# Retention's first head built beside the mLSTM's last norm, the first row fetch signalled by a GpSimd copy, softmax sums moved ahead of the last tile

**Trace summary.** How to read it: one execution, slowest core, us unless ns; L and a number is a source line. 1 busy time by engine, 2 the same in 40 slices (tenths; PEclk the granted TensorE clock), 3 DMA queues, 4 the chain that set the end, 5 groups by cost and what they waited for, 6 DMA issues and landing times. The chain is left out here.

```text
span 2076.5 us, 24216 instructions
## 1 busy us (share of the span) xinstructions
PE 1934.4 (93%) x9130; PEld 1260.0 (61%) x9130; DVE 1412.7 (68%) x1509; ACT 1071.9 (52%) x959; POOL 498.2 (24%) x194
## 2 busy tenths in 40 slices
PE   5999999889599999999994999999689999999998
PEld 3777755467366666666662777676556666666664
DVE  4736235543788888888984553364578888888986
ACT  3350222321477777676763222352257777776764
POOL 1000000000124343333312220000016353545452
PEclk9999976889799999999996999899789999999999
DMA  5211220014599999999974122243569999999993
GB/s 176 82 55 68 84 82 14 0 42 152 198 372 377 392 381 387 381 387 378 388 293 148 41 81 82 80 145 114 205 221 374 390 376 391 376 394 377 389 381 135
DMA packets 151811, 487.37 MB, mean 235 GB/s; under 512 B 17060, under 2 KB 25764, under 8 KB 151752
## 3 DMA queue, kind: packets, MB, share of 16 engines
q1 hardware_dynamic: 137168, 452.13, 57.6%
q0 software_dynamic: 7168, 17.32, 3.8%
q10 hardware_dynamic: 7416, 17.12, 2.4%
HBM read 467.56 MB, written 17.30 MB: 233 GB/s over the span
## 5 line engine op out<-in xcount | busy, mean ns | idle before, releaser
L660 DVE TENSOR_TENSOR ring_r<-ring,arena_r 128x4096 fp32r<-128x4096 f32 x190 | 832.3, 4421 | 0.2
L578 PE MATMUL bank<-arena_r 128*66 128x512 f32 x3072 | 759.0, 394 | 0.4 <-DVE arena_r L687 0.4
L655 ACT ACTIVATE arena_r<-ring 128x4096 fp32r<-128x4096 f32 x192 | 692.6, 3625 | 37.8 <-PE bank L578 25.6
L578 PEld LDWEIGHTS bank<-arena_r 128*66 128x66 f32 x3072 | 418.2, 137 | 284.9 <-issue 3.5
L578 PE MATMUL bank<-ring_r,arena_r 128*66 128x512 f32 x1536 | 396.9, 394 | 0.0
L578 PEld LDWEIGHTS bank<-ring_r,arena_r 128*66 128x66 f32 x1536 | 204.9, 137 | 132.2 <-DVE ring_r L660 0.4
L159 PE MATMUL bank<-ring_r 128*128 128x512 f32 x896 | 216.9, 393 | 0.0
L159 PEld LDWEIGHTS bank<-ring_r 128*128 128x128 f32 x896 | 166.0, 188 | 35.4
L789 POOL DMA_INDIRECT out_h<-arena,small x16 | 88.0, 5498 | 289.1 <-ACT arena L711 289.1
L777 POOL DMA_INDIRECT arena<-h_normed,small x32 | 127.8, 3993 | 28.8 <-POOL small L774 28.8
L159 PE MATMUL bank<-ring_r,arena_r 128*128 128x512 f32 (+1 forms) x488 | 118.6, 401 | 7.3 <-DVE small_r L966 4.8
(11 more groups left out here) (278 smaller groups left out, 1693.2 us busy)
## 6 DMA issues: line engine op xcount, KB each, us to landing
ring<-in_expert_w_gate SPq DMA_DIRECT2D x64, 2048.0 KB, 11.0
ring<-in_expert_w_up SPq DMA_DIRECT2D x64, 2048.0 KB, 11.5
ring<-in_expert_w_down SPq DMA_DIRECT2D x64, 2048.0 KB, 10.3
ring<-in_even_w_in SPq DMA_DIRECT2D x8, 2048.0 KB, 9.2
ring<-in_odd_w_in SPq DMA_DIRECT2D x6, 2048.0 KB, 8.8
uT<-in_rpb_tiles SPq DMA_DIRECT2D x14, 512.0 KB, 3.8
ring<-in_even_w_out SPq DMA_DIRECT2D x2, 2048.0 KB, 8.3
arena<-h_mid ACTq DMA_DIRECT2D x8, 512.0 KB, 5.4
```

Of the source, the lines that this page charges most:

```text
L578: ins = pe.matmul(bank[banks[half]][0:CAP, :], high(lhs[a_](4 * rows + k)), high(w(k)), start=(rows == 0 and (a_, b_, k) == (0, 0, 0)), st ...
L655: act.activation(high(self.wh[self.HIGH_OF[j]]), ring[:, s], ACT.Copy).then_inc(self.w_hi, 1)
L660: dve.tensor_tensor(high(ring[:, s]), ring[:, s], part(self.wh[self.HIGH_OF[j]]), ALU.subtract).then_inc(self.w_lo, 1)
```

**Old kernel.**

| | us |
|---|---|
| median of 3 executions | 2077.73 |
| lowest, highest | 2074.61, 2082.77 |
| the profiled execution, its own time | 2078.99 |
| its span | 2076.5 |
| PE busy | 1934.4 (93%) |
| DVE busy | 1412.7 (68%) |
| ACT busy | 1071.9 (52%) |
| POOL busy | 498.2 (24%) |

**Computes.**

```python
# layer 0: four mLSTM heads, four retention heads (both directions), concatenated
m_out = sigmoid(mo) * rms_norm(h_m, m_norm_g)
# retention, written out: for each head and direction,
#   out[q] = sum_k (q . k) * exp(log_gamma * distance(q, k)) * v[k],  k on that direction's side
r_out = silu(rg) * rms_norm(h_r, r_norm_g)
h = h + concatenate([m_out, r_out]) @ w_out

# every layer: experts choose tokens
u = rms_norm(h, ffn_norm_g)
aff = softmax(u @ w_router, axis=-1)               # 528 x 16
gate, idx = top_k(swapaxes(aff, 1, 2), 66)         # 66 tokens for each expert
xs = u[idx]
hdn = silu(xs @ w_gate[e]) * (xs @ w_up[e])
h = h.at[idx].add((hdn @ w_down[e]) * gate)
```

**Modification.** Three edits. The tables of retention's first head are made by ACT once the mLSTM's last product is there, ahead of the last squares; DVE does that head's weights (`weigh(0)`) between combining the last mLSTM head and applying its norm; and the fence between mLSTM and retention is gone on all four engines. One scratch tile (`Em2`) moves to another place. In the expert selection, the softmax of the first two views is finished before the logits of the last tile are waited for. The semaphore that follows the first row fetch is raised by a small GpSimd copy instead of by GpSimd's queue.

```diff
--- before.py
+++ after.py
@@ -459,33 +459,33 @@
 
             def select_dve(self, dve, step):
                 dve.wait_ge(self.consts_in, 32)
-                for n, t0, t1 in self.VIEWS:
-                    w = t1 - t0
-                    dve.wait_ge(self.logits, 2 * self.l + (2 if t1 == NT else 1))
+                def shift(n, t0, t1):
                     lg = self.logits_of(n, t0, t1)
                     step(dve.tensor_reduce(self.stat[0:n, t0:t1], lg, AX.X, ALU.max))
-                    ins = dve.tensor_tensor(self.aff[0:n, t0:t1], lg,
-                                            self.stat[0:n, t0:t1].unsqueeze(2).broadcast_to([n, w, NE]), ALU.subtract)
-                    if t0:
-                        ins.then_inc(self.sub, 1)
-                    else:
-                        step(ins)
-                    if t1 == NT - 1:
-                        dve.memset(self.affW[:, :, :], 0.0)
-                        step(dve.memset(self.work, -1.0))
-                for i, (n, t0, t1) in enumerate(self.VIEWS):
+                    return dve.tensor_tensor(self.aff[0:n, t0:t1], lg,
+                                             self.stat[0:n, t0:t1].unsqueeze(2).broadcast_to([n, t1 - t0, NE]), ALU.subtract)
+
+                def scale(n, t0, t1):
                     w = t1 - t0
-                    dve.wait_ge(self.exp, 3 * self.l + i + 1)
                     step(dve.tensor_reduce(self.stat[0:n, 5 + t0:5 + t1], self.aff[0:n, t0:t1], AX.X, ALU.add))
                     step(dve.reciprocal(self.stat[0:n, 10 + t0:10 + t1], self.stat[0:n, 5 + t0:5 + t1]))
                     x, r = self.aff[0:n, t0:t1], self.stat[0:n, 10 + t0:10 + t1]
-                    ins = dve.tensor_tensor(self.affW[0:n, t0:t1].rearrange("p t (z e) -> p t z e", e=NE)[:, :, 0:3:2],
-                                            x.unsqueeze(2).broadcast_to([n, w, 2, NE]),
-                                            r.unsqueeze(2).unsqueeze(3).broadcast_to([n, w, 2, NE]), ALU.mult)
-                    if t1 == NT:
-                        ins.then_inc(self.aff_ready, 1)
-                    else:
-                        step(ins)
+                    return dve.tensor_tensor(self.affW[0:n, t0:t1].rearrange("p t (z e) -> p t z e", e=NE)[:, :, 0:3:2],
+                                             x.unsqueeze(2).broadcast_to([n, w, 2, NE]),
+                                             r.unsqueeze(2).unsqueeze(3).broadcast_to([n, w, 2, NE]), ALU.mult)
+
+                dve.wait_ge(self.logits, 2 * self.l + 1)
+                step(shift(*self.VIEWS[0]))
+                shift(*self.VIEWS[1]).then_inc(self.sub, 1)
+                dve.memset(self.affW[:, :, :], 0.0)
+                step(dve.memset(self.work, -1.0))
+                dve.wait_ge(self.exp, 3 * self.l + 2)
+                step(scale(*self.VIEWS[0]))
+                step(scale(*self.VIEWS[1]))
+                dve.wait_ge(self.logits, 2 * self.l + 2)
+                shift(*self.VIEWS[2]).then_inc(self.sub, 1)
+                dve.wait_ge(self.exp, 3 * self.l + 3)
+                scale(*self.VIEWS[2]).then_inc(self.aff_ready, 1)
 
                 dve.wait_ge(self.affT, self.once)
                 dve.tensor_copy(self.work[0:NE, 0:NM], bank[0][0:NE, 0:NM])
@@ -1279,6 +1279,7 @@
                         ret.consts(act)
                     if d and h:
                         self.squares(act, h - 1)
+                ret.act_first(act)
                 self.squares(act, NH - 1)
 
             def squares(self, act, h):
@@ -1363,6 +1364,8 @@
                         self.norm.dve_apply(dve, h - 1)
                 take(2 * NH - 1)
                 combine(2 * NH - 1)
+                dve.wait_ge(ret.consts_in, 80)
+                ret.weigh(dve, step, 0)
                 self.norm.dve_mean(dve, NH - 1)
                 self.norm.dve_apply(dve, NH - 1)
 
@@ -1393,7 +1396,7 @@
                 dm = uflat[0:NM, 8 * T - NR:8 * T]
                 self.dm = [dm, dm[:, ::-1]]
                 self.meta_distances = dm
-                self.Em2 = ar(EV["rows"] + 768, NR)[0:NM]
+                self.Em2 = ar(EV["tmp"], NR)[0:NM]
                 self.norm = HeadNorm(1, EVT["sgr"])
 
             def consts(self, act):
@@ -1449,16 +1452,23 @@
                         pe.wait_ge(self.msd, 1)
                     pe.matmul(bank[bk][0:NM, o:o + HD], self.mm[:, h], v(0, NM), start=True, stop=True).then_inc(self.oprod, 1)
 
+            def act_table(self, act, h):
+                act.activation(self.E[:, 384:896], self.DF, ACT.Exp, scale=self.lg(0, h))
+                act.activation(self.E[:, 0:384], self.DB[:, 0:384], ACT.Exp, scale=self.lg(1, h))
+                act.activation(self.ED, self.DB[:, 384:512], ACT.Exp, scale=self.lg(1, h))
+                act.activation(self.Em, self.dm[0], ACT.Exp, scale=self.lg(0, h, NM))
+                act.activation(self.Em2, self.dm[1], ACT.Exp, scale=self.lg(1, h, NM)).then_inc(self.table, 1)
+
+            def act_first(self, act):
+                act.wait_ge(self.consts_in, 80)
+                act.wait_ge(mlstm.oprod, 2 * NH)
+                self.act_table(act, 0)
+
             def act(self, act, step):
-                act.wait_ge(self.consts_in, 80)
                 for h in range(NH):
                     if h:
                         act.wait_ge(self.sd, h)
-                    act.activation(self.E[:, 384:896], self.DF, ACT.Exp, scale=self.lg(0, h))
-                    act.activation(self.E[:, 0:384], self.DB[:, 0:384], ACT.Exp, scale=self.lg(1, h))
-                    act.activation(self.ED, self.DB[:, 384:512], ACT.Exp, scale=self.lg(1, h))
-                    act.activation(self.Em, self.dm[0], ACT.Exp, scale=self.lg(0, h, NM))
-                    act.activation(self.Em2, self.dm[1], ACT.Exp, scale=self.lg(1, h, NM)).then_inc(self.table, 1)
+                        self.act_table(act, h)
                     if h == 0:
                         for i in range(NH):
                             for d in range(2):
@@ -1473,25 +1483,23 @@
                 act.wait_ge(self.comb, NH)
                 self.norm.act(act, NH - 1)
 
+            def weigh(self, dve, step, h):
+                dve.wait_ge(self.table, h + 1)
+                diag = self.E[:, 384:512]
+                step(dve.tensor_tensor(diag, diag, self.MF, ALU.mult))
+                step(dve.tensor_tensor(self.ED, self.ED, self.MB, ALU.mult))
+                step(dve.tensor_tensor(diag, diag, self.ED, ALU.add))
+                step(dve.tensor_tensor(self.Em, self.Em, self.Em2, ALU.add))
+                dve.wait_ge(self.sprod, h + 1)
+                if h >= 2:
+                    dve.wait_ge(self.oprod, h - 1)
+                for kt in range(4):
+                    dve.scalar_tensor_tensor(self.SD[h % 2][:, kt], bank[kt][:, :], HEAD_SCALE,
+                                             self.E[:, 384 - 128 * kt:896 - 128 * kt], ALU.mult, ALU.mult)
+                dve.scalar_tensor_tensor(self.SDm[h % 2], bank[4][0:NM, :], HEAD_SCALE, self.Em, ALU.mult,
+                                         ALU.mult).then_inc(self.sd, 1)
+
             def dve(self, dve, step):
-                dve.wait_ge(self.consts_in, 80)
-                def weigh(h):
-                    dve.wait_ge(self.table, h + 1)
-                    diag = self.E[:, 384:512]
-                    step(dve.tensor_tensor(diag, diag, self.MF, ALU.mult))
-                    step(dve.tensor_tensor(self.ED, self.ED, self.MB, ALU.mult))
-                    step(dve.tensor_tensor(diag, diag, self.ED, ALU.add))
-                    step(dve.tensor_tensor(self.Em, self.Em, self.Em2, ALU.add))
-                    dve.wait_ge(self.sprod, h + 1)
-                    if h >= 2:
-                        dve.wait_ge(self.oprod, h - 1)
-                    for kt in range(4):
-                        dve.scalar_tensor_tensor(self.SD[h % 2][:, kt], bank[kt][:, :], HEAD_SCALE,
-                                                 self.E[:, 384 - 128 * kt:896 - 128 * kt], ALU.mult, ALU.mult)
-                    dve.scalar_tensor_tensor(self.SDm[h % 2], bank[4][0:NM, :], HEAD_SCALE, self.Em, ALU.mult,
-                                             ALU.mult).then_inc(self.sd, 1)
-
-                weigh(0)
                 dve.wait_ge(self.mexp, 1)
                 dve.wait_ge(self.pre, 1)
                 for h in range(NH):
@@ -1501,7 +1509,7 @@
                                          HEAD_SCALE, self.mm, ALU.mult, ALU.mult).then_inc(self.msd, 1)
                 for h in range(NH):
                     if h < NH - 1:
-                        weigh(h + 1)
+                        self.weigh(dve, step, h + 1)
                     dve.wait_ge(self.oprod, h + 1)
                     if h >= 2:
                         dve.wait_ge(self.norm.done, h - 1)
@@ -2190,7 +2198,6 @@
                     even_in.act(act, step, gates)
                     fenced(act)
                     mlstm.act(act, step)
-                    fenced(act)
```

(5 more changed lines are left out.)

**After the run.** Change in run time: -0.92%.

| | before | changed |
|---|---|---|
| median of 15 executions, us | 2077.91 | 2061.29 |
| lowest to highest, us | 2074.61 to 2090.83 | 2058.84 to 2074.65 |
| ratio, 95% interval | | 0.9908 (0.9891 to 0.9924) |
| the profiled execution, its own time, us | 2078.99 | 2061.29 |
| its span, us | 2076.5 | 2059.5 |

The account below looks back on a forecast made before the run. It took short chains between engines as the bound where the change acts, and TensorE in the expert loops. Gains of 6.7, 3.9 and 1.8 us sum to 12.4, to 2065.3, taken as 2066 us; 8 chances in 10 for 2060 to 2074.

Parts of the forecast that it names:

- The 0.7 us that the forecast set aside for losses in the expert loops: Expert loops: the terms summed to 2065.3 us, and 2066 was taken since some gain may be lost there.
- Retention's first head: Between first and second retention scores: tables start near 368.5, TensorE goes on at about 378.4, not 385.13; gives 6.7 us.
- Row fetch: First row fetch of each layer: signal raised behind it, VectorE starts later, fetch out 1.9 us sooner; twice, 3.9 us.
- Softmax with the first views done ahead: Expert selection's softmax: the last view's sum no longer waits behind other views' sums; some 0.9 us, twice: 1.8 us.
- The forecast's way to the other side: Expert loops entered at another phase: more GpSimd and VectorE collisions, late rows, 15 us lost over 32 experts, about 2080.

**Why the prediction was wrong.**

The forecast was 2066 us, a gain of 0.57%, by a sum of three terms: 6.7 us at retention's first head, 3.9 us for two row fetches, 1.8 us for two softmax tails. Measured were 2061.29 us and a ratio of 0.9908 (0.9891 to 0.9924). The direction was right and the three shortenings it named were there; the size of the gain was too small, as it left out what the clock gives behind the earlier rows. At the 2077.73 us that were known before, the ratio stands for 2058.6 us. The 0.7 us that the forecast set aside for losses in the expert loops were not the reason: from the loop of layer 1 to its end, 0.3 us were lost.

The main cause of the outcome is that two waits of TensorE got shorter, in nearly equal parts. At retention's first head its idle fell from 10.15 to 3.33 us, which gave 6.9 us; at the entry of the two expert loops the waiting and the slow matmuls behind it gave 8.0 us (4.1 from earlier rows, 3.9 from the clock). With 1.9 us from the softmax that is 16.8 of the 17.0 us between the traces; the smaller shifts elsewhere, of up to 0.8 us and of either sign, nearly cancel.

- **Retention's first head, 6.7 us forecast for tables that start at the mLSTM's last product: right.** The trace gives 6.9 us, through the path described: tables at 368.25, multiplies released by the scores, TensorE on at 377.88. Three further traces with both the order and the removed fence give 5.7 to 6.8 us, less where TensorE's first scores took longer (up to 6.36 us in place of 5.18): these scores now lie on the path. With this part alone the kernel was 8 us faster (interval 3 to 13). The prediction left open what the fence did; with the fence put back, 3.2 of the 6.9 us were lost, since TensorE then waited for the last norm, and 3.7 kept.
- **Row fetch, "twice (two layers): 3.9 us": the step that failed, in size.** The forecast was that the fetch would fall from 3.07 to about 1.1 us, once VectorE is held back until it is out, and the rows land 1.9 us sooner. That held: 1.18 and 1.06 us, rows 2.0 and 2.1 us sooner. But the step ended there, and took what TensorE did behind the rows as fixed. It was not: before, TensorE was idle 2.9 us between its warming matmuls (unused ones that keep it busy until the rows come) and the rows, and took the stretch from the rows' first transpose to the expert loop's first weight load at a granted clock of 0.68; now the gap was gone, the clock 1.00 and 0.96, and the stretch took 7.9 and 8.1 us in place of 10.0 and 9.9. The term measured 8.0 us, twice the forecast. That this stretch is shorter by the clock is shown from both sides. With the rows as late as before and the warming doubled, that stretch fell to 7.8 us in both layers; with the rows early and the warming left out it went back to 9.8 and 9.5 us.
- **The clock term is not certain.** With the fetch's signal moved alone, the stretch took 9.5 us in one layer and 7.9 in the other; in a second trace of the changed kernel, 8.0 and 9.5 us. With the fence put back it took 9.4 and 9.5 us, the first of them with no gap at all behind the warming. So of the eight entries with early rows and with warming, four ran at the full clock, which is worth 1.8 to 2.1 us each, and in four the clock fell during the first matmuls, which left 0.4 to 0.6 us. Of the six entries behind a gap of 2.3 us or more (rows late, or no warming) none kept the higher clock, and both with the doubled warming did. Closing the gap makes the higher clock possible; what decides between the two is open, and that both layers had it in the first trace is in part luck. The 3.9 us of that trace are the upper end, and the fetch's part is worth between about 5 and 8 us. The kernel with only that edit was 7 us faster (interval 2 to 13).
- **Softmax with the first views done ahead, 1.8 us: right for the tail.** From the last tile's maximum to TensorE's transposes it fell from 2.36 to 1.41 us in layer 1 and from 2.37 to 1.41 us in layer 0, 1.9 us in all. In layer 1 this trace gave nearly all of it back just before, as eight transposes of TensorE took 1.97 us in place of 1.21. The softmax order was not run alone.
- **The forecast's way to the other side**, that the loops lose 15 us as GpSimd's transfers and VectorE's subtractions collide more often, did not come. From the loop's first weight load to the last weighted rows layer 1 took 541.97 us before and 542.31 us after. The sends of the weighted rows were even shorter: before, 15 of the 16 took about 5.8 us, in the changed kernel 7 of 16 and the others 1.5 us, and the loop was no shorter for it.
- **Some of the ratio is not the change's, as far as the traces tell.** The ratio stands for 19 us, the traces for 17. A single execution of either kernel can be about 10 us longer in layer 1's attention, a stage that the change doesn't touch: 336 us from the norm's first transpose to the output's in the first traces of both, 346.5 us in the second trace of the changed kernel, 346.5 us with the fetch's signal alone moved and 346.8 us with the warming alone doubled. Of the first 15 executions of the kernel before 3 took over 2087 us, and of the changed kernel 2 over 2073 us; later, 16 of 43 of the kernel before took over 2087 us and 4 of 7 of the changed kernel 2069 to 2072 us. Whether the change makes the longer stage rarer can't be told from these counts and stays open. The second measurement of the changed kernel, 0.9923 (0.9890 to 0.9955), stands for 16 us (9 to 23) and holds the traces' 17 us.

**What to carry to other kernels.**

When a wait ahead of a TensorE stretch is shortened, cost two things: the wait, and the clock at which TensorE comes out of it. Read the durations of the matmuls behind the wait against the same matmuls later on, and where the gap nearly vanishes, forecast the gain as a range whose upper end has them at the higher clock. Where an indirect transfer is issued from GpSimd, look at what VectorE does in that microsecond, and signal VectorE from behind the transfer's instruction rather than from the queue ahead of it.

**What the runs showed of the hardware.**

**The fetch and VectorE.** An indirect fetch issued while VectorE ran a 2.29 us subtraction took 3.07 to 3.17 us in each of the traces with the old signal (both layers, three kernels), and ended about 0.9 us after VectorE; with VectorE held back it took 1.06 to 1.18 us. It matters which starts first: this subtraction started 0.15 us ahead of the fetch in layer 1, while the next fetch, 0.19 us ahead of a subtraction of the same size, took 1.13 us. Nor does every such overlap stretch a transfer: the send of the last expert but one started 0.04 us behind a 4.4 us subtraction and took 5.76 us in the kernel before, and 0.02 us behind one and took 1.51 us in the changed kernel. The Trainium skill, SBUF — State Buffer, section "A bandwidth-pool intuition that's wrong (but worth ruling out)", describes a GpSimd-issued DMA that is blocked until VectorE's copy ends rather than slowed in proportion; the trace agrees in kind (3.07 us, of which 1.1 needed). The Trainium skill, SBUF — State Buffer, section "Who interferes with whom", tells of a probe in which a copy stalled such a DMA and a tensor_tensor did not, with a reason that is marked as inferred; here VectorE's instruction was a tensor_tensor (a subtraction of two inputs) and the fetch was nearly three times as long beside it, and the measurement decides.

**The clock in the attention stage.** Early in layer 1's attention TensorE waits 2.0 to 4.3 us for VectorE. Behind that wait it ran at the lower level (eight matmuls in 1.5 to 2.0 us that had taken 1.0), and how long it stayed there differed. View by stretches from the end of that wait to 1347, first of the changed kernel's first trace, then of its second:

```profile
1317.28:1347.00 29.72, 29.72 (x186) 23.72 (x187) 17.45 (x76) 14.02 (x50) 0.00 (x0) 0.83 0.29 90
```

```profile
1317.50:1347.00 29.50, 29.50 (x119) 23.51 (x120) 11.53 (x51) 10.35 (x36) 0.00 (x0) 0.50 0.21 59
```

TensorE is busy throughout both, at a mean granted clock of 0.83 and at 0.50, and does 186 matmuls in the one and 119 in the other. The kernel is the same, and its attention stage took 336 us in the one and 346.5 us in the other, so this is worth about 10 us between two executions of one program, more than any single part of this change. What decides when the clock comes back there was not tried.
